# Two-layer hybrid backbone on one core: norm roots per token in columns, scaled tiles in PSUM, the convolution rounded inside the projection, and the first modulation weights fetched together

## The chip, the core and the metric

The kernel runs on 1 core of one Trainium2 chip. The metric is the device time of one execution, in microseconds; lower is better. The kernel before takes 1876.32 us (median of 3 runs, 1867.37 to 1876.82).

## What is computed

Two layers over 512 latent tokens (batch 1) and 256 context tokens, width 1024. Each sub-layer is normed before and after and modulated by `c` (context tokens by `c_ctx`):

```
mod   = silu(c) @ mod_w[layer] + mod_b[layer]       # shifts, scales and gates, 6 x 1024
h     = rms_norm(x, g_pre) * (1 + scale) + shift    # rms over the 1024 channels of a token
x     = x + gate * rms_norm(mixer(h), g_post)
layer 0: mixer = windowed attention and RWKV-7 heads, one input, one output projection; then MLP
layer 1: mixer = (gate_b * conv3(gate_c * u)) @ w_out, with gate_b, gate_c, u from h @ w_in; then MLP
MLP   = square(relu(h @ w1)) @ w2                   # hidden width 4096
rms_norm(y) = y * rsqrt(mean(y * y) + 1e-6) * g
```

## The kernel before, in words

Everything is float32 and kept transposed: 128 channels in the partitions, tokens along the free axis. A stream tensor such as `x` or `yb` is 8 tiles of 128 x 512 (`KT` = 8, `T` = 512).

**Dense products.** The weights come as a stream of 1 MB blocks (`A["w"]`, 256 output columns each), by SP into `raw[n % 2]`. A block is split in two rounded parts: `act_hi` (L190, ScalarE) or `dve_hi` (L197, VectorE) makes the high part, `pool_lo` (L203, GpSimd) the rest, and `pe_block` (L209) multiplies three of the four combinations with the likewise split input `h[0]`, `h[1]`: per output tile 8 k-tiles x 3 matmuls of 128 x 512. SP fetches block n + 2 when block n's split is done (`sp_next`, L182). `tile_done` and `tile_free` pass PSUM banks between PE and who empties them. `is_mod` and `nth` (L156, L159) count uses of a buffer.

**The start** (L264 to L400). Blocks 0 to 7 of the stream are the first modulation weights. SP fetches two, and each next one when a buffer has been used. In `modulation` (L321) PE has `cs` (silu of `c` and `c_ctx`, two columns) as the stationary operand and moves 256 weight columns, so the result is two rows; ScalarE copies the rows (L301) and PE transposes them into columns (L344). Between blocks 1 and 2, PE sums the squares of x and context over the partitions with a stationary matrix of ones (L336, L337), so the sum of a token stands in all 128 partitions, and root (L294, L295) and reciprocal (L362) are taken of 128 x 768. VectorE scales tiles (L374, L376), ScalarE shifts and rounds them (L310, L315), VectorE (even tiles, L387) and GpSimd (odd tiles, L398) make the low parts. GpSimd makes the low part of the first weight block (L396) in the middle of these.

**`norms`** (L1648) stands after each sub-layer, four times. `dense` (L1596) or `mlp` (L1775) leaves the squares of y summed over the k-tiles in `acc` (`SquareSum.add`, L1582) and `over_channels` (L1591) sums them over the partitions in one matmul. In the block: PE runs `keep_warm(6)` (matmuls without a use, L171), or in the second norm 32 one-column matmuls for late modulation columns (L1710). ScalarE takes the root (L1683), VectorE the reciprocal (L1730), scales y (L1733) and adds even tiles to x (L1736), GpSimd the odd ones (L1767). ScalarE squares x (L1681), PE sums (L1714), again root and reciprocal (L1741), and tiles of the next input are scaled (L1748), shifted (L1696, L1700), rounded (L1698) and their low parts made (L1758, L1772), while PE starts the first block on them (L1717). VectorE's first operation is the high part of a weight block (L1723). The last norm has no second half and sends x out tile by tile (L1689).

**The convolution** (L1929 to L1985). `dense` runs the 12 blocks of the input projection; ScalarE copies all 24 tiles out of PSUM (L1645). `convolution` (L1936) on VectorE multiplies u by gate_c (L1945), takes the three taps (L1946, L1948) and multiplies by gate_b (L1950), each step linked to the one before. Then a block of its own follows, in which ScalarE rounds the eight tiles (L1969), VectorE takes the residuals (L1978) and PE runs `keep_warm(5)` and the first block of the output projection (L1964). Engine order within a block is program order; blocks are separated by a barrier.

## Time and profile before

| | us |
|---|---|
| median of 3 runs | 1876.32 |
| lowest, highest run | 1867.37, 1876.82 |
| the profiled execution | 1864.56 |
| its span, first to last instruction | 1862.7 |
| its mean granted clock of TensorE | 0.948 |

The span is 1.9 us shorter than the execution. The profile names each engine (PE the matmuls, PEld its weight loads, DVE VectorE, ACT ScalarE, POOL GpSimd, SP the queue that fetches weights), the line in the kernel, and what an engine waited for. A float32 matmul shows as two records. Times in a timeline are from the span's start. [...]

### The profile page before, as it was taken

Reading aid. Unit: us, or ns where it says so; the run is one execution under the profiler, and the core shown is the slowest. Engines: PE = TensorE matmul, PEld = TensorE weight load, DVE = VectorE, ACT = ScalarE, POOL = GpSimd, SP = SyncE. Lnnn points to the kernel's source line nnn. Section 1 sums busy time; section 2 is a strip of 40 time slices with the busy share of each in tenths; the row PEclk is TensorE's granted clock in tenths of the full one; section 3 lists DMA queues with packets and bytes.
Section 4 is the critical chain, followed back from the end, with each engine's and each line's share of the span. In section 5 each row is a group of like instructions: output and inputs, shape, how many; then the busy total and the mean of one; then the engine's idle time right before and its main releaser. Section 6 shows DMA issues by size and latency. Waiting matters only on the chain. (4 is left out here: it accounts for less than half of the span.)

```text
span 1862.7 us, 35286 instructions
## 1 busy us (share of the span) xinstructions
PE 1652.6 (89%) x15302; PEld 1294.3 (69%) x15302; DVE 799.7 (43%) x1083; ACT 578.4 (31%) x830; POOL 888.3 (48%) x352
## 2 busy tenths in 40 slices
PE   6699978958898887688999999989988799999995
PEld 2388847646777776364888888858867378888884
DVE  1421257666776763666211112680085821212125
ACT  2333235345353331414322223132221331323220
POOL 0443201039869580424778878843423434444442
PEclk9899989979999998798999999979999899999997
DMA  5341100003222131111443443311212112232221
GB/s 225 113 146 46 67 1 1 0 1 116 82 84 97 60 126 48 51 68 48 158 156 136 151 142 135 135 46 68 90 68 91 45 68 91 94 110 90 90 90 45
DMA packets 23449, 161.89 MB, mean 87 GB/s; under 512 B 2592, under 2 KB 3232, under 8 KB 4640
## 3 DMA queue, kind: packets, MB, share of 16 engines
q1 hardware_dynamic: 21744, 153.96, 23.3%
q10 hardware_dynamic: 1584, 6.13, 0.8%
q8 instruction: 100, 1.64, 0.4%
q14 instruction: 21, 0.17, 0.0%
HBM read 157.98 MB, written 2.10 MB: 86 GB/s over the span
## 5 line engine op out<-in xcount | busy, mean ns | idle before, releaser
L206 POOL TENSOR_TENSOR v<-raw,v 128x2048 fp32r<-128x2048 f32 x80 | 374.9, 4687 | 422.7 <-ACT v L195 348.6
L222 PE MATMUL bank<-hm,v 128*128 128x512 f32 x2304 | 538.8, 395 | 21.0 <-DVE hm L1758 10.0
L222 PEld LDWEIGHTS bank<-hm,v 128*128 128x128 f32 x2304 | 438.2, 191 | 122.3 <-issue 17.2
L222 PE MATMUL bank<-hid,v 128*128 128x512 f32 x1536 | 349.5, 389 | 0.0
L222 PEld LDWEIGHTS bank<-hid,v 128*128 128x128 f32 x1536 | 288.3, 188 | 59.9
L195 ACT ACTIVATE v<-raw 128x2048 fp32r<-128x2048 f32 x73 | 139.9, 1916 | 418.8 <-PE bank L222 418.8
L222 PE MATMUL bank<-h,w 128*128 128x512 f32 (+1 forms) x792 | 153.7, 357 | 14.2 <-POOL w L206 11.2
L1887 DVE TENSOR_TENSOR bank<-bank,rl 128x512 f32<-128x512 f32 x64 | 44.8, 700 | 275.9 <-ACT rl L1866 275.9
L222 PEld LDWEIGHTS bank<-h,w 128*128 128x128 f32 x792 | 129.8, 190 | 38.4 <-issue 13.4
L890 POOL TENSOR_TENSOR raw<-raw,cs 128x2048 f32<-128x2048 f32 x24 | 89.9, 3745 | 43.0 <-DVE at L1335 43.0
L1901 DVE TENSOR_TENSOR yb<-bank,yb 128x512 f32<-128x512 f32 x48 | 33.2, 692 | 170.8 <-PE bank L222 170.6
L894 POOL TENSOR_TENSOR raw<-raw 128x1024 f32<-128x1024 f32 (+1 forms) x48 | 95.9, 1998 | 3.8
L206 POOL TENSOR_TENSOR w<-raw,w 128x2048 fp32r<-128x2048 f32 x11 | 51.5, 4685 | 86.7 <-ACT w L195 86.7
L646 POOL TENSOR_TENSOR kk<-kk,knorm x32 | 12.4, 389 | 155.2 <-DVE knorm L785 155.2
L175 PE MATMUL bank<-cst 128*128 128x512 f32 x132 | 66.4, 651 | 7.7 <-PEq L1599 4.8
L1866 ACT ACTIVATE rl<-bank 128x512 f32<-128x512 f32 x64 | 37.6, 588 | 93.9 <-PE bank L222 74.1
L222 PE MATMUL bank<-ho,wo 128*128 128x512 f32 x192 | 50.1, 422 | 15.5 <-POOL ho L1566 11.0
L503 DVE TENSOR_TENSOR nb<-pad 128x770 f32<-128x770 f32 (+1 forms) x15 | 15.6, 1038 | 107.1 <-ACT pad L474 107.1
L206 POOL TENSOR_TENSOR wo<-raw,wo 128x2048 fp32r<-128x2048 f32 x4 | 19.4, 4849 | 83.9 <-ACT wo L195 83.9
L1585 DVE TENSOR_TENSOR ysq<-yb 128x512 f32<-128x512 f32 x28 | 45.4, 1622 | 32.3 <-ACT yb L1645 31.7
L1811 POOL TENSOR_TENSOR mprod<-mraw,cs 128x2048 f32<-128x2048 f32 x16 | 57.9, 3620 | 0.1
L222 PEld LDWEIGHTS bank<-ho,wo 128*128 128x128 f32 x192 | 38.7, 205 | 27.2 <-issue 13.0
(277 smaller groups left out, 2304.8 us busy)
## 6 DMA issues: line engine op xcount, KB each, us to landing
raw<-w_in SPq DMA_DIRECT2D x127, 1024.0 KB, 4.7
mraw<-wm_in SPq DMA_DIRECT2D x16, 1024.0 KB, 4.8
xres<-x_in ACTq DMA_DIRECT2D x1, 2048.0 KB, 9.3
xres<-x_in SPq DMA_DIRECT2D x1, 2048.0 KB, 9.1
out_T<-xres ACTq DMA_DIRECT2D x8, 256.0 KB, 2.0
kk<-ctx_in ACTq DMA_DIRECT2D x1, 1024.0 KB, 13.9
csa<-csa_in SPq DMA_DIRECT2D x1, 960.0 KB, 4.6
cst<-cst_in ACTq DMA_DIRECT2D x1, 864.0 KB, 17.3
```

Source lines behind the costliest of these rows:

```text
L175: nc.tensor.matmul(out[:, 0:width], K("ones"), cst[:, 0:width], start=True, stop=True)
L195: nc.scalar.activation(W[0][n % 2][:], raw[n % 2][:], ACT.Copy).then_inc(hi_ready[n % 2], 1)
L206: nc.gpsimd.tensor_tensor(W[1][n % 2][:], raw[n % 2][:], W[0][n % 2][:].bitcast(F32), SUB)\
L222: last = nc.tensor.matmul(bank(b(s, m), 0, hi - lo), W[w][s][:, k, m * P:(m + 1) * P], H[h][:, k, lo:hi], start=(k == 0 and w == h == 0), ...
L503: link(nc.vector.tensor_tensor(nb[:, a:N + 2], pad[j % 2][:, a:N + 2], pad[j % 2][:, a + 2:N + 4], ADD))
L890: nc.gpsimd.tensor_tensor(r[:], r[:], cs[:, :, 0].unsqueeze(2).to_broadcast([P, KT, 256]), MUL)\
L894: nc.gpsimd.tensor_tensor(r[:, 0:w, :], r[:, 0:w, :], r[:, w:2 * w, :], ADD).then_inc(mprod_ready, 1)
L1585: nc.vector.tensor_tensor(self.acc[:] if t == 0 else self.sq[:], y, y, MUL).then_inc(self.ready, 1)
L1811: nc.gpsimd.tensor_tensor(mprod[:], mraw[:], cs[:, :, 0].unsqueeze(2).to_broadcast([P, KT, 256]), MUL).then_inc(mprod_ready, 1)
L1866: nc.scalar.activation(rl[t % 2][:], bank(2 * (n % 2) + m), ACT.Relu)\
L1887: nc.vector.tensor_tensor(sq[t % 2], bank(2 * (n % 2) + m), rl[t % 2][:], MUL)\
L1901: i = nc.vector.tensor_tensor(yb[:, c, :], o, yb[:, c, :], ADD)
```

## The change

1. **Roots per token in columns.** The squares become the stationary operand and one column of ones the moving one, so a token's sum stands in one partition: `token_sums`, one matmul for 128 tokens, one column. Root and reciprocal are taken of 4 (at the start 6) columns. `over_partitions` spreads the reciprocals: a column broadcast as the stationary operand times the identity, 128 columns. The per-tile sums are added by a `tensor_reduce`. The last tile's square isn't added to `acc` but summed by its own matmuls.
2. **Scaled tiles through PSUM.** The scalings read the spread reciprocals in PSUM and not a copy in SBUF; scaled y, and even tiles of the scaled x, are written to PSUM. All additions to x are VectorE's.
3. **The convolution rounded at once.** VectorE reads u from PSUM; ScalarE rounds tile k after a later tile's work in the same block, VectorE takes the residual; the split of the first two output blocks and PE's first output block move into the projection's block. The block between them and its `keep_warm(5)` are gone.
4. **First modulation weights fetched together.** They have a tensor of their own, `wm0`. Seven blocks are issued at once to places not yet in use, the eighth when the second has been used. Weights are the stationary operand and `cs` the two moving columns, so results are columns and no row copy or transpose is needed.

```diff
-    S_MOD0A, S_IN, S_MOD, S_OUT, S_MLP0, S_CIN, S_COUT, S_MLP1 = 0, 8, 19, 43, 47, 79, 91, 95
+    S_IN, S_MOD, S_OUT, S_MLP0, S_CIN, S_COUT, S_MLP1 = 0, 11, 35, 39, 71, 83, 87
+    LATE, EARLY = 16, 8
...
+    def token_sums(pe, src, out, start, stop, groups=TG):
+        for g in range(groups):
+            last = nc.tensor.matmul(out[:, g:g + 1], src[:, g * P:(g + 1) * P], K("ones", 0, 1), start=start, stop=stop)
+        return last
+    def over_partitions(pe, cols, out, groups=TG):
+        for g in range(groups):
+            last = nc.tensor.matmul(out[:, g * P:(g + 1) * P], cols[:, g:g + 1].to_broadcast([P, P]), K("ident"),
+                                    start=True, stop=True)
+        return last
...
+        early = [raw[i][:].rearrange("p k m -> p (k m)") for i in range(2)] \
+            + [t[:, 2048 * j:2048 * (j + 1)] for t, m in zip(flat, (2, 2, 1)) for j in range(m)]
+        early.append(early[1])
...
-                sp_load(sp, 0)
-                sp_load(sp, 1)
-                with sp.Fori(0, S_IN // 2) as turn:
-                    n = 2 * turn
-                    for s in range(2):
-                        sp_next(sp, s, n)
+                for n in range(EARLY - 1):
+                    sp.dma_start(early[n], A["wm0"][n]).then_inc(early_in[n], 16)
+                sp.wait_ge(early_used, 1)
+                sp_load(sp, S_IN)
+                sp.wait_ge(early_used, 2)
+                sp.dma_start(early[EARLY - 1], A["wm0"][EARLY - 1]).then_inc(early_in[EARLY - 1], 16)
+                sp.wait_ge(early_used, EARLY)
+                sp_load(sp, S_IN + 1)
                 sp_next(sp, S_IN)
...
-                nc.scalar.activation(rst[:, 0:C], bank(3, 0, C), ACT.Sqrt, bias=small[:, 0:1], scale=1.0 / D)
-                nc.scalar.activation(rst[:, C:N], bank(2), ACT.Sqrt, bias=small[:, 0:1], scale=1.0 / D)\
+                act.wait_ge(total_ready, 1)
+                nc.scalar.activation(rst[:, 0:GD], total, ACT.Sqrt, bias=small[:, 0:1], scale=1.0 / D)\
                     .then_inc(root_ready, 1)
...
                 def modulation(n):
-                    pe.wait_ge(raw_loaded[n % 2], 16 * (n // 2 + 1))
-                    at = (n % 2) * 256
-                    for k in range(KT):
-                        last = nc.tensor.matmul(bank(4 + n // 2, at, at + 256)[0:2], cs[:, k, :], raw[n % 2][:, k, :],
-                                                start=k == 0, stop=k == KT - 1)
-                    last.then_inc(mod_used[n % 2], 1)
+                    pe.wait_ge(early_in[n], 16)
+                    for m in range(2):
+                        at = 2 * (2 * n + m)
+                        for k in range(KT):
+                            last = nc.tensor.matmul(bank(1, at, at + 2),
+                                                    early[n][:, 256 * k + m * P:256 * k + (m + 1) * P], cs[:, k, :],
+                                                    start=k == 0, stop=k == KT - 1)
+                    last.then_inc(early_used, 1)
...
-                    nc.tensor.matmul(bank(2), K("ones"), sq[k % 2][:, C:N], start=k == 0, stop=k == KT - 1)
-                    nc.tensor.matmul(bank(3, 0, C), K("ones"), sq[k % 2][:, 0:C], start=k == 0, stop=k == KT - 1)\
+                    token_sums(pe, sq[k % 2], sums0[:, k * GD:(k + 1) * GD], True, True, GD)\
                         .then_inc(sq_used if k < KT - 1 else ssum_done, 1)
-                for n in range(2, S_IN):
+                for n in range(2, 6):
                     modulation(n)
-                for t in range(2 * S_IN):
-                    pe.wait_ge(row_copied, t // 4 + 1)
-                    last = nc.tensor.transpose(bank(1, 2 * t, 2 * t + 2), rows[:, t * P:(t + 1) * P],
-                                               K("ident", 0, 2)[0:2])
-                last.then_inc(col_done, 1)
+                pe.wait_ge(inv_ready, 1)
+                over_partitions(pe, rst[:, 0:GC], bank(2, 0, C), GC)
+                over_partitions(pe, rst[:, GC:GD], bank(3)).then_inc(rst_done, 1)
+                for n in range(6, EARLY):
+                    modulation(n)
                 keep_warm(6, bank(6))
...
         def over_channels(self, pe):
-            pe.wait_ge(self.ready, 2 * KT - 1)
-            nc.tensor.matmul(bank(6), K("ones"), self.acc[:], start=True, stop=True)
+            pe.wait_ge(self.ready, 2 * KT - 3)
+            token_sums(pe, self.acc, bank(6, 0, TG), True, True)
+            pe.wait_ge(self.ready, 2 * KT - 2)
+            token_sums(pe, self.sq, bank(6, TG, 2 * TG), True, True)
...
+            def scratch(k):
+                return hf[k % 4][:] if k % 2 else bank(k // 2 % 2)
...
                                 nc.tensor.matmul(bank(4, t, t + 1), late[:, t * P:(t + 1) * P], K("ones", 0, 1),
                                                  start=True, stop=True)
+                        pe.wait_ge(inv_ready, 1)
+                        over_partitions(pe, rcol[:, 0, :], bank(6)).then_inc(rst_done, 1)
+                        keep_warm(4, bank(5))
                         for k in range(KT):
                             pe.wait_ge(sq_ready, k + 1)
-                            nc.tensor.matmul(bank(7), K("ones"), sq[k % 2][:], start=k == 0, stop=k == KT - 1)\
+                            token_sums(pe, sq[k % 2], bank(4, TG * (k + 8), TG * (k + 9)), True, True)\
                                 .then_inc(sq_used, 1)
-                        keep_warm(5, bank(5))
+                            if k % 2:
+                                keep_warm(1, bank(5))
+                        keep_warm(1, bank(5))
+                        pe.wait_ge(inv_ready, 2)
+                        over_partitions(pe, rcol[:, 1, :], bank(7)).then_inc(rst_done, 1)
+                        keep_warm(3, bank(5))
                         pe_block(pe, n0, W, h, parts=one, ready=lambda k: (h_ready[k % 2], k // 2 + 1))
...
+                    dve.wait_ge(rst_done, 1)
+                    for k in range(KT):
+                        if k >= 2:
+                            dve.wait_ge(x_ready[k % 2], k // 2)
+                        nc.vector.scalar_tensor_tensor(bank(k % 2), yb[:, k, :], nsc[:, 2, k:k + 1], bank(6), MUL,
+                                                       MUL).then_inc(t_ready, 1)
+                        if k:
+                            dve.wait_ge(t_ready, k)
+                            nc.vector.tensor_tensor(x[:, k - 1, :], x[:, k - 1, :], bank((k - 1) % 2), ADD)\
+                                .then_inc(x_ready[(k - 1) % 2], 1)
...
-                        nc.vector.scalar_tensor_tensor(hf[k % 4][:], x[:, k, :], nsc[:, 3, k:k + 1], rst[1][:], MUL,
+                        nc.vector.scalar_tensor_tensor(scratch(k), x[:, k, :], nsc[:, 3, k:k + 1], bank(7), MUL,
                                                        MUL).then_inc(hf_ready, 1)
...
+            def residual(k):
+                dve.wait_ge(chi_ready, k + 1)
+                nc.vector.tensor_tensor(hc[1][:, k], conv[:, k, :], hc[0][:, k].bitcast(F32), SUB).then_inc(clo_ready, 1)
...
-                link(nc.vector.tensor_tensor(u[:, k, 1:T + 1], u[:, k, 1:T + 1], c, MUL))
+                link(nc.vector.tensor_tensor(u[:, k, 1:T + 1], bank(2 * (n % 2) + k % 2), c, MUL))
+                dve.sem_inc(tile_free[n % 2][k % 2], 1)
...
+                if k:
+                    residual(k - 1)
+            residual(KT - 1)
+        def rounded(act, t):
+            for k in range(KT):
+                if t == min(2 * KT + k + 1, 3 * KT - 1):
+                    act.wait_ge(c_ready, k + 1)
+                    nc.scalar.activation(hc[0][:, k], conv[:, k, :], ACT.Copy).then_inc(chi_ready, 1)
+        def projection(pe):
+            pe_block(pe, S_COUT, W, hc, parts=one, ready=lambda k: (clo_ready, k + 1))
...
+        dense(S_CIN, 12, lambda t: gates[:, t, :] if t < 2 * KT else None, W, h,
+              beside=convolution, following=projection, behind=rounded)
+        dense(S_COUT, 4, lambda t: yb[:, t, :], W, hc, SquareSum(st))
```

In the new norm the small scale factors are made before the high part of the weight block, and `tensor_reduce` opens VectorE's work; `dense` splits two blocks more when something follows (SP's and GpSimd's loops one turn longer).

## Rows read from the trace of the kernel before

**Rows 1.** The page: busy time, granted clock in 40 slices, costliest group, fetches.
```profile
PE 1652.6 (89%) x15302; PEld 1294.3 (69%) x15302; DVE 799.7 (43%) x1083; ACT 578.4 (31%) x830; POOL 888.3 (48%) x352
...
PEclk9899989979999998798999999979999899999997
...
L206 POOL TENSOR_TENSOR v<-raw,v 128x2048 fp32r<-128x2048 f32 x80 | 374.9, 4687 | 422.7 <-ACT v L195 348.6
...
raw<-w_in SPq DMA_DIRECT2D x127, 1024.0 KB, 4.7
```

**Rows 2.** Timeline of 0 to 95 us: start, duration, engine, line, operation, count, idle before.
```profile
13.96 9.42 PE L326 MATMUL bank<-raw,cs 128*2 128x256 f32 x32 [13.96 <-DMA raw<-w_in]
...
33.84 7.07 PE L326 MATMUL bank<-raw,cs 128*2 128x256 f32 x32
...
59.82 0.19 DVE L365 TENSOR_TENSOR mod<-bank,prm 128x32 f32<-128x32 f32 x1 [19.83 <-PE bank L344]
...
71.70 4.98 DVE L376 SCALAR_TENSOR_TENSOR vT<-xres,nsc,kk 128x512 f32<-128x512 f32 x1
...
85.41 6.42 PE L222 MATMUL bank<-h,w 128*128 128x512 f32 x27 [1.88 <-POOL h L398]
```

**Rows 3.** Timeline of the first norm block, 824 to 867 us.
```profile
824.97 1.13 PE L1594 MATMUL bank<-yacc,cst 128*128 128x512 f32 x2 [2.21 <-DVE yacc L1588]
...
827.56 7.08 PE L175 MATMUL bank<-cst 128*128 128x512 f32 x12 [1.46 <-PEq L165]
...
833.53 3.35 DVE L1730 RECIPROCAL nrst<-nrst 128x512 f32<-128x512 f32 x1
...
836.92 1.42 DVE L1733 SCALAR_TENSOR_TENSOR yb<-yb,nsc,nrst 128x512 f32<-128x512 f32 x2
...
854.87 2.08 DVE L1748 SCALAR_TENSOR_TENSOR nhf<-xres,nsc,nrst 128x512 f32<-128x512 f32 x3
...
865.78 1.34 POOL L1772 TENSOR_TENSOR hm<-nhf,hm 128x512 fp32r<-128x512 f32 x1 [0.35 <-ACT hm L1698]
```

**Rows 4.** Instructions on the norm's tiles: least, median, longest, in ns.
```profile
L1748 DVE SCALAR_TENSOR_TENSOR nhf<-xres,nsc,nrst x24: 736/745/1774, 854.9 to 1489.1; 128x512 f32<-128x512 f32 x24
...
L1700 ACT ACTIVATE hm<-nhf,mod x4: 707/715/722, 855.7 to 863.6; 128x512 fp32r<-128x512 f32 x4
```

**Rows 5.** Small matmuls on PE's timeline, then busy time by stretch with granted clock.
```profile
556.98 2.84 PE L1076 MATMUL bank<-cst,msum 128*128 128x1 f32 x24
...
1218.69 13.78 PE L1710 MATMUL bank<-cst,late 128*128 128x1 f32 x64 [1.47 <-PEq L165]
...
1213.00:1217.20 4.20, 1.32 (x3) 0.30 (x2) 2.81 (x4) 0.00 (x0) 0.19 (x1) 0.96 0.00 0
...
1225.00:1232.60 7.60, 7.60 (x37) 7.60 (x37) 7.57 (x7) 1.26 (x2) 1.78 (x2) 0.50 0.38 138
1232.60:1240.00 7.40, 7.40 (x12) 2.58 (x11) 7.40 (x8) 2.89 (x5) 4.81 (x3) 0.68 0.00 0
```

**Rows 6.** A product in the MLP (page), then the timeline around the convolution.
```profile
L1887 DVE TENSOR_TENSOR bank<-bank,rl 128x512 f32<-128x512 f32 x64 | 44.8, 700 | 275.9 <-ACT rl L1866 275.9
...
1366.47 5.21 DVE L1950 TENSOR_TENSOR gates<-gates 128x512 f32<-128x512 f32 x1
...
1392.48 13.63 DVE L1978 TENSOR_TENSOR hm<-gates,hm 128x512 fp32r<-128x512 f32 x8
...
1403.15 11.45 PE L222 MATMUL bank<-hm,v 128*128 128x512 f32 x42 [3.83 <-DVE hm L1978]
```

**Rows 7.** Timeline of the second and the third norm block.
```profile
1228.03 1.42 DVE L1733 SCALAR_TENSOR_TENSOR yb<-yb,nsc,nrst 128x512 f32<-128x512 f32 x2
...
1453.11 8.41 PE L175 MATMUL bank<-cst 128*128 128x512 f32 x12 [1.46 <-PEq L165]
```

**Rows 8.** Timeline of the last norm block.
```profile
1844.14 0.69 ACT L1683 ACTIVATE nrst<-bank,small 128x512 f32<-128x512 f32 x1 [25.16 <-PEq L165]
...
1848.33 1.42 DVE L1733 SCALAR_TENSOR_TENSOR yb<-yb,nsc,nrst 128x512 f32<-128x512 f32 x2
```

More of the change, by code:

```diff
@@ L1611, in _ @@
                         squares.add(dve, t)
+            ahead = following is not None
             @block.sync
             def _(sp):
-                with sp.Fori(0, nb // 2 - 1) as turn:
+                with sp.Fori(0, nb // 2 - 1 + ahead) as turn:
                     up = 2 * turn
@@ L1621, in _ @@
             def _(pool):
-                with pool.Fori(0, nb // 2 - 1) as turn:
+                with pool.Fori(0, nb // 2 - 1 + ahead) as turn:
                     up = 2 * turn
@@ L1635, in _ @@
                     squares.over_channels(pe)
+                if ahead:
+                    following(pe)
             @block.scalar
@@ L1642, in _ @@
                         act.wait_ge(tile_done[n % 2][m], nth(n))
-                        if m == 1 and j + 2 < nb:
+                        if m == 1 and (j + 2 < nb or ahead):
                             act_hi(act, n + 2, W)
-                        nc.scalar.activation(evac(2 * j + m), bank(2 * (n % 2) + m), ACT.Copy)\
-                            .then_inc(tile_free[n % 2][m], 1)
+                        if evac(2 * j + m) is not None:
+                            nc.scalar.activation(evac(2 * j + m), bank(2 * (n % 2) + m), ACT.Copy)\
+                                .then_inc(tile_free[n % 2][m], 1)
+                        if behind:
+                            behind(act, 2 * j + m)
     def norms(layer, g_post, gate_tile, g_pre=None, pre_layer=None, pre_tile=None, n0=None, late=None):
@@ L1764, in _ @@
                         pool_lo(pool, n0, W)
-                    for k in range(1, KT, 2):
-                        pool.wait_ge(t_ready, k + 1)
-                        nc.gpsimd.tensor_tensor(x[:, k, :], x[:, k, :], yb[:, k, :], ADD).then_inc(x_odd, 1)
                     if rounds == 2:
@@ L2023 @@
     w_in = np.concatenate([w_in[:, 0:512], w_in[:, 768:1280], w_in[:, 512:768], w_in[:, 1280:]], axis=1)
[L2024 removed]
+    stream = [blocks(w_in), blocks(v["mod_w"][0][:, 2 * D:]),
               blocks(v["mod_w"][1][:, :2 * D]), blocks(v["ab_w_out"][0])] + mlp(0) + \
```

143 lines of the change are left out of this document (64 added, 79 removed).

## The prediction

> **What bounds the kernel now.** I read the page first. PE is busy for nearly the whole span and its clock sits near full in most slices, with dips [rows 1]. So a microsecond is won where PE stands still for others, at the start, at the four norm blocks and around the convolution, or lost where PE itself gets more to do. I then read each of those stretches in order of time, and the granted clock in them.
>
> The start: eight blocks of modulation weights go through PE as 64 matmuls, or 128 pairs of a weight load and a matmul, 256 columns wide; 32 of them take 7.07 us at the full clock [rows 2]. They begin at 13.96 us, the sums of squares stand between them, and VectorE has the modulation at 59.82. From there the normed tiles are made until the first projection block's last pairs start at 85.41. In that stretch VectorE stands 4.98 us in one scaling that reads two SBUF tiles, while GpSimd makes the low weights [rows 2].
>
> A norm block: PE sums over partitions from 824.97, the block starts at 827.56, VectorE waits behind the low weights until 833.53, spends 3.35 us on a reciprocal of 128x512, scales from 836.92, and the same again before it makes the layer's input from 854.87; GpSimd starts the last tile of it at 865.78 [rows 3]. Such a scaling takes 736 ns at the least and 1774 at the most [rows 4]: the long ones run beside a GpSimd operation.
>
> **The price that decides.** A matmul with one or two moving columns costs its weight load. [...] 24 pairs took 2.84 us with the clock full [rows 5], 0.118 us each. [...]
>
> **Start, part by part.** The weights are now the stationary operand: 8 blocks x 16 matmuls = 256 pairs. The sums per token are 8 x 6 matmuls = 96 pairs, in place of wide ones. Spreading the reciprocals over partitions is 6 matmuls = 12 pairs. All 364 stand on PE's queue ahead of the modulation's result. PE begins them after 14 us of idling, and in the kernel before the first 32 pairs took 9.42 us where later ones took 7.07 [rows 2], so I take the lower level from the first on; nothing wide comes until keep_warm. 364 x 0.215 = 78.4 us, from 13.96 to 92.4. VectorE's modulation is then at 92.5 and not 59.82: +32.7. At the full clock it is 364 x 0.118 = 43.1, to 57.1: -2.7. These are the ends; the low clock is the nearer row. The early fetch hides nothing: seven blocks go out at once, but PE has them in 6.9 us each and DMA brings 1 MB in 4.7 us [rows 1]; the eighth waits for the second to be used, some 27 us, and is needed last. SP's wait before the second projection block is late by as much, and that block is wanted 14 us later still. The transposes and row copies go.
>
> The scalings now read their second factor from PSUM. VectorE with one operand in PSUM isn't held by GpSimd: the products in the MLP keep a mean of 0.70 us beside it, where a product of two SBUF tiles took 5.21 us beside GpSimd [rows 6]. So the 4.98 us stall goes; what is late next is the residual of tile 4, which still reads two SBUF tiles and waits for the low weights. I follow the tiles through: the last one ready 4.7 us earlier relative to the start, PE's first block 4.5 us. Bounds 0 and -7. Start: +32.7 - 4.5 = **+28.2**.
>
> **Norm blocks.** Four have a last square in place of square, addition and sum: the addition of 0.69 us goes from the path, four column sums replace one wide one: -0.7 each.
>
> To the first scaling. Small column operations cost some 0.2 us (0.19 [rows 2]), and the small scale factors come before the copy that starts GpSimd, so VectorE is ready 2 us into the block. But the spread over partitions is queued on PE behind keep_warm, 7.08 us [rows 3] or 8.41 [rows 7], and costs 8 pairs, about 1.2 us. Scaling then starts 8.3 us into the block, against 9.4: -1.1; in the third norm 9.6: +0.2. In the second norm it is queued behind the 32 late matmuls, 13.78 us, and costs 1.7 at the low clock: start at 15.7 us, against 1228.03 - 1218.69 = 9.3 [rows 5, 7]: **+6.3**. These three sum to +5.4.
>
> From the first scaling to the first input tile: 854.87 - 836.92 = 17.95 us now [rows 3]. VectorE takes over GpSimd's four additions: 16 operations x 0.75 = 12.0 us, as long as before. Then a square, the sums of the last tile, two keep_warm matmuls (0.86 each at full clock), the spread: 16.8 at the full clock, -1.1. Behind it stands the clock again. Beside the sums PE has only one wide matmul per two tiles, so in 3.0 us. If it falls in the middle, two tiles cost 16 x 0.215 + 1.7 = 5.1 us against VectorE's 3.0, PE becomes the bound, and I get 24.3: +6.3. The clock fell once after a last wide stretch and one lone wide matmul [rows 5], which resembles this; but each norm starts it high. I take the middle, +2.6 each, with both ends for the range.
>
> Making the input: VectorE no longer stands beside GpSimd (736 to 1774 ns [rows 4]); ScalarE's chain, eight shifts of 0.72 us [rows 4] and four copies hardly shorter, then bounds it with the last tile's low part: 11.1 against 867.1 - 854.87 = 12.3 us: -1.2.
>
> Sum over three: 3 x (-0.7 + 2.6 - 1.2) + 5.4 = **+7.5**. Ends: -3.6 and +18.6.
>
> Last norm: no keep_warm ahead. Root and reciprocal took 1848.33 - 1844.14 = 4.2 us [rows 8]; now three column operations and a spread at the low clock, 3.0. With the sum: **-1.9**. Between -3 and -1.
>
> **Convolution.** Now PE waits through a block boundary, a copy and eight differences that take 13.63 us behind GpSimd; it gets its last tile's work at 1403.15 and ends at 1414.6 [rows 6]. After the change the rounding runs beside the projection and PE goes on into the output block. But VectorE's chain per tile grows to 4.3 us, GpSimd makes two more blocks of low weights in that stretch (4.69 us each [rows 1], once per two tiles), and a chain of two-SBUF operations can't pass it. Two tiles need 7.2 us of such operations out of 10.9 - 4.7 = 6.2 free ones. I follow it tile by tile: VectorE ends at 1401.5 and PE near 1408.5. **-6.0**; ends -12 (no backlog) and -3.
>
> **Sum**: 28.2 + 7.5 - 1.9 - 6.0 = **+27.8 us**. The profiled execution took 1864.56 us (span 1862.7), so 1892.4 there. The three runs stand at 1867.37, 1876.32 and 1876.82, the profiled one 11.8 below their median: added to the lowest it is 1895, to the median 1904. I give 1899.
>
> **Rivals.** (a) The forecast's mechanism with the clock high in all norm passes: 28.2 - 3.6 - 7.9 = +16.7, 1884 to 1893. For it: the clock is up when each pass starts. (b) With the clock falling in all three: +39, 1906 to 1915. For it: one wide matmul in 3.0 us. [...] (d) The convolution gains its full 12 us and more: 6 less on any of these. (e) Not what it says: the columns are computed, but their gain hides behind keep_warm and the late matmuls; that is already in the sum.
>
> **Chances.** Forecast with mixed clocks 0.38, (a) 0.24, (b) 0.22, (c) 0.12, anything else 0.04. About 0.5% (9.4 us) is what a measurement of this kernel can tell from no change. Of (c) most is faster by less than that or near it: faster 0.10. Same 0.15: part of (c), and (a) beside a lucky convolution. Slower 0.75. The range 1876 to 1917 takes in (a), (b) and the ends of the convolution, and leaves (c) out.
>
> **What would show it.** The modulation's last pair at about 92 us, 0.21 us a pair; if it is near 57 the forecast falls with its largest term. The first scaling of the second norm about 16 us into its block, behind the late matmuls. Granted clock 0.5 somewhere in the norms' square sums, with ScalarE waiting for PE there. Scalings all near 0.75 us. The output projection starting right behind the last gate tile, PE waiting in it for the residuals. Any of the start's pairs at 0.118 us or the modulation before 65 us would make me wrong in sign.

## The result, and the profile after

The change makes the kernel slower: 1904.5 us (median of 4 runs, 1902.11 to 1909.06) against 1871.84 us for the kernel before (4 runs, the three given above and one at 1866.05), a ratio of 1.0183 with a 95% interval of 1.0148 to 1.0218. The forecast was 1899 in 1876 to 1917. The profiled execution took 1906.83 us, its span 1905.1.

The page of the profile after, to be held against [rows 1]: PE is busy 73 us more, VectorE and GpSimd less, and the clock's slices look much the same.

```profile
PE 1725.7 (91%) x15778; PEld 1404.0 (74%) x15778; DVE 744.9 (39%) x1102; ACT 570.0 (30%) x818; POOL 854.7 (45%) x336
...
PEclk9989989997899999788999999979998799999998
```

The page doesn't say where. A table by stage does: each stage ends where the next block's first instruction, of whichever engine, starts behind a barrier (in a timeline, the rows with `<-PEq L165`). "Middle" is attention, recurrence and the projection behind them, whose instructions the change leaves as they were. All in us, from one profiled execution each:

```
              start  proj.  middle  norm1  mlp0   norm2  conv   out   norm3  mlp1   last
before        92.81 146.29 588.44  47.99 343.14  47.28 149.28  37.86  48.09 342.96 18.56
after        121.27 146.31 601.97  48.81 341.87  53.97 144.02  37.60  50.98 341.94 16.36
difference   +28.46  +0.02 +13.53  +0.82  -1.27  +6.69  -5.26  -0.26  +2.89  -1.02 -2.20
```

Outside the middle the differences sum to +28.9 us. The middle's +13.5 is taken up further down.

The start, timeline of PE with two rows of VectorE, against [rows 2]:

```profile
13.92 13.78 PE L346 MATMUL bank<-cs,raw 128*128 128x2 f32 x64 [13.92 <-DMA raw<-wm_in]
27.56 20.62 PE L183 MATMUL bank<-cst,kk 128*128 128x1 f32 x96
...
75.35 2.91 PE L189 MATMUL bank<-cst,kk 128*128 128x128 f32 x12
78.05 6.83 PE L346 MATMUL bank<-cs,att_buf 128*128 128x2 f32 x32
84.74 6.97 PE L346 MATMUL bank<-cs,raw 128*128 128x2 f32 x32
91.56 7.00 PE L175 MATMUL bank<-cst 128*128 128x512 f32 x12
```
```profile
91.74 0.19 DVE L387 TENSOR_TENSOR mod<-bank,prm 128x32 f32<-128x32 f32 x1 [41.41 <-PE bank L346]
...
102.71 6.08 DVE L411 SCALAR_TENSOR_TENSOR h<-mixed_in,mod,h 128x256 fp32r<-128x256 f32 x2 [0.67 <-ACT h L329]
```

Read the column of counts first: a record here is one weight load with its matmul, the prediction's "pair", and 64 of them in 13.78 us are 0.215 us each, block after block, with no idle time between. VectorE waits 41 us for the last of them. The 4.98 us scaling of [rows 2] is gone, and the residual at 102.71 now stands 6.08 us in its place, behind GpSimd's low weights (4.54 us from 101.75).

The second and third norm, PE and then VectorE:

```profile
1260.24 13.78 PE L1753 MATMUL bank<-cst,late 128*128 128x1 f32 x64 [1.68 <-PEq L165]
1273.88 2.06 PE L189 MATMUL bank<-cst,nrcol 128*128 128x128 f32 x8
...
1507.99 1.92 PE L183 MATMUL bank<-cst,nsq 128*128 128x1 f32 x16
1509.77 1.10 PE L175 MATMUL bank<-cst 128*128 128x512 f32 x2
1510.71 2.85 PE L183 MATMUL bank<-cst,nsq 128*128 128x1 f32 x16
1513.41 2.05 PE L175 MATMUL bank<-cst 128*128 128x512 f32 x2
1515.26 3.41 PE L183 MATMUL bank<-cst,nsq 128*128 128x1 f32 x16
```
```profile
1275.97 1.41 DVE L1787 SCALAR_TENSOR_TENSOR bank<-yb,nsc,bank 128x512 f32<-128x512 f32 x2 [14.08 <-PE bank L189]
...
1504.75 1.42 DVE L1787 SCALAR_TENSOR_TENSOR bank<-yb,nsc,bank 128x512 f32<-128x512 f32 x2 [7.27 <-PE bank L189]
...
1528.87 0.76 DVE L1811 SCALAR_TENSOR_TENSOR bank<-xres,nsc,bank 128x512 f32<-128x512 f32 x1 [4.30 <-PE bank L189]
```

In the third norm two tiles' sums (16 records) go from 1.92 to 3.41 us, the wide matmul behind them from 1.10 to 2.05. The windows of the third norm give the clock beside it (seventh value after the stretch: PEclk):

```profile
1503.00:1510.00 7.00, 7.00 (x35) 4.62 (x34) 5.14 (x8) 1.71 (x3) 0.00 (x0) 1.00 0.43 152
1510.00:1514.00 4.00, 4.00 (x19) 3.41 (x19) 3.89 (x7) 1.75 (x4) 0.00 (x0) 0.67 0.00 0
1514.00:1523.00 9.00, 9.00 (x33) 7.04 (x32) 2.77 (x4) 1.58 (x3) 4.60 (x1) 0.50 0.07 13
```

PE is busy in every microsecond of it and the clock falls all the same, from 1.00 to 0.67 and 0.50. In the convolution VectorE's chain runs beside GpSimd (4.67 us from 1403.78, 4.63 from 1437.28), where two operations that otherwise take 1.54 us together take 5.9, and PE waits for its residuals (compare [rows 6]):

```profile
1403.07 5.94 DVE L2018 SCALAR_TENSOR_TENSOR gates<-u,prm,gates 128x512 f32<-128x512 f32 x2
...
1436.55 5.91 DVE L2018 SCALAR_TENSOR_TENSOR gates<-u,prm,gates 128x512 f32<-128x512 f32 x2
```
```profile
1443.84 1.65 PE L237 MATMUL bank<-hc,v 128*128 128x512 f32 x3 [6.08 <-DVE hc L2003]
1447.98 9.60 PE L237 MATMUL bank<-hc,v 128*128 128x512 f32 x30 [2.49 <-DVE hc L2003]
```

### The profile page after: what moved, and what is told of

Same layout as the page of the kernel before. It is cut to its first block and busy times, and to the rows that moved or that the text cites. A ratio compares the mean times of both kernels' runs of the same rounds, so it can differ in the third digit from the quotient of the medians.

```text
span 1905.1 us, 36206 instructions
## 1 busy us (share of the span) xinstructions
PE 1725.7 (91%) x15778; PEld 1404.0 (74%) x15778; DVE 744.9 (39%) x1102; ACT 570.0 (30%) x818; POOL 854.7 (45%) x336
## 5 line engine op out<-in xcount | busy, mean ns | idle before, releaser
L237 PE MATMUL bank<-hm,v 128*128 128x512 f32 x2112 | 484.8, 390 | 9.2 <-PEq L165 4.3
L237 PEld LDWEIGHTS bank<-hm,v 128*128 128x128 f32 x2112 | 395.2, 188 | 99.1 <-POOL hm L1832 9.4
L237 PEld LDWEIGHTS bank<-h,w 128*128 128x128 f32 x792 | 130.5, 191 | 32.7 <-issue 10.0
L175 PE MATMUL bank<-cst 128*128 128x512 f32 x164 | 93.2, 710 | 3.4 <-PEq L165 3.4
L237 PE MATMUL bank<-ho,wo 128*128 128x512 f32 x192 | 48.9, 415 | 16.1 <-POOL ho L1590 11.0
L175 PEld LDWEIGHTS bank<-cst 128*128 128x128 f32 x164 | 34.6, 227 | 37.4 <-issue 37.2
L221 POOL TENSOR_TENSOR wo<-raw,wo 128x2048 fp32r<-128x2048 f32 x4 | 19.3, 4833 | 86.1 <-ACT wo L210 86.1
```

The costliest lines, as they stand in the source:

```text
L175: nc.tensor.matmul(out[:, 0:width], K("ones"), cst[:, 0:width], start=True, stop=True)
L221: nc.gpsimd.tensor_tensor(W[1][n % 2][:], raw[n % 2][:], W[0][n % 2][:].bitcast(F32), SUB)\
L237: last = nc.tensor.matmul(bank(b(s, m), 0, hi - lo), W[w][s][:, k, m * P:(m + 1) * P], H[h][:, k, lo:hi], start=(k == 0 and w == h == 0), ...
```

## Experiments: which part costs

**All but the start's part.** The weights' fetch, the modulation and the sums of the start stay as before the change (`early[n]` and `wm0` gone, `raw[n % 2]` back); norms and convolution are as after it.

> The change without its part at the start (modulation weights, sums of squares, scalings there as before); norms and convolution as changed. By the clock theory of the start the +28.5 us that the start costs go away and the rest stays: against the kernel before -12 to -2 us, with the modulation on VectorE at about 60 us and not 91.7. If the 13.5 us that the middle (attention and the recurrence) took longer in the changed kernel's profile are an effect of the start's part, they go too and this is faster than the kernel before by some 7 us; if they come and go from execution to execution, or belong to the other parts, they may stay in its profile. Rival: the norms and the convolution carry the loss; then this stays 20 us or more slower.

Measured: 1873.92 us (10 runs) against 1870.29, ratio 1.0019 (0.9996 to 1.0041). Its stages are start 92.0, norms 48.9, 56.7 and 50.9, convolution 143.8, last 16.3. So whether the rest of the change wins or loses can't be told. In the profile the norms give away 13.1 us and convolution and last norm save 7.7. The expected -12 to -2 us was missed, and so was the rival's 20 us slower; the second norm alone took 9.4 us more than before.

**The start's part alone.** Everything from `norms` on is as before.

> The start's part alone on the kernel before. By the clock theory +28 us at the start: modulation on VectorE at 91.7 us; nothing else differs, so about 1.5% slower than before. If the middle's 13.5 us follow from the start's part, +42. Rival: the start's loss hides behind something later, then it is near the kernel before.

Measured: 1901.61 us against 1870.29, ratio 1.0181 (1.0148 to 1.0214), as large as that of the whole change. The start took 117.6 us. That is 3.7 us less than in the kernel after, and the timeline says why: the 32 records behind the 128-column spread took 3.71 us here and 6.83 there, 0.116 against 0.213 us each. So the same instructions took two times in two executions. The granted clock reads 0.99 here from 77.52 to 81.1 us and 0.50 from 82 to 86; in the kernel after it reads 1.00 there, and no change of it is recorded before 101 us.

**Is it the clock at the start?** Wide matmuls ahead of the small ones:

```diff
+                pe.wait_ge(early_in[0], 16)
+                for _ in range(6):
+                    nc.tensor.matmul(bank(5), early[0][:, 0:P], early[0][:, 0:512], start=True, stop=True)
                 modulation(0)
```

> The changed kernel with six 512-column matmuls ahead of the start's small ones. They take some 7 to 8 us. Clock theory: the first pairs behind them take 0.118 us and not 0.215, in steps that show the two levels; whether the clock then holds through 364 small pairs is open: if it holds, 43 us instead of 78, so -27 us; if it falls as soon as only small ones run, a few us are won and the six lose them, -2 to +6. Rival, the load itself takes 0.215 us for these operands at any clock: no pair gets faster, +7.

Timeline of PE, then the granted clock:

```profile
20.74 10.36 PE L346 MATMUL bank<-cs,raw 128*128 128x2 f32 x64
30.96 20.62 PE L183 MATMUL bank<-cst,kk 128*128 128x1 f32 x96
...
78.75 2.91 PE L189 MATMUL bank<-cst,kk 128*128 128x128 f32 x12
81.45 4.08 PE L346 MATMUL bank<-cs,att_buf 128*128 128x2 f32 x32
```
```profile
22.00:25.00 3.00, 3.00 (x27) 3.00 (x26) 0.00 (x0) 0.00 (x0) 0.00 (x0) 0.89 1.01 421
25.00:28.00 3.00, 3.00 (x16) 3.00 (x16) 0.00 (x0) 0.00 (x0) 0.00 (x0) 0.50 1.02 423
```

27 records in three microseconds at 0.89, 16 in the next three at 0.50: the small ones took 0.11 us each while the clock was high and 0.19 behind, and it fell under them. So the rival, 0.215 us at any clock, is out, and the branch "a few us are won and the six lose them" held: 1908.84 us, ratio 1.0202 (1.0182 to 1.0222). The wide ones put off the first block by 6.8 us, it gained 3.4, and the 32 records behind the 128-column spread gained 2.8 more (4.08 against 6.83); the start ends at 121.5 us against 121.3 after the change.

**Wide ones in between.** The same, with one more wide matmul within each block, after each tile's square sums and after blocks 2 to 5:

```diff
                         for k in range(KT):
                             last = nc.tensor.matmul(bank(1, at, at + 2), ...
+                        if m == 0:
+                            wide(1, early[n])
```

> The kernel after the change, with six 512-column matmuls ahead of the start's modulation and one more between its halves, after each square sum and after each block. If the 364 small pairs are slow (0.215 us) only because the clock falls during them, every pair now takes about 0.118 us and the modulation stands on VectorE near 83 us in place of 91.6: 8 us less than the kernel after the change. If pairs stay at 0.215 us, the added wide matmuls make it 10 to 20 us longer.

The second expectation held, and by more than its 10 to 20 us: 1935.22 us, ratio 1.0359 (1.0288 to 1.043), the start 157.5 us. From 26 us on the rows alternate like this:

```profile
26.01 2.05 PE L355 MATMUL bank<-raw 128*128 128x512 f32 x2
27.86 3.41 PE L346 MATMUL bank<-cs,raw 128*128 128x2 f32 x16
31.13 2.05 PE L355 MATMUL bank<-raw 128*128 128x512 f32 x2
32.98 3.41 PE L346 MATMUL bank<-cs,raw 128*128 128x2 f32 x16
```

A wide one stands between every 16 small ones (12 in the square sums), and the records keep these lengths per matmul until the 128-column spread at 111 us, at a granted clock of 0.50 from 26 to 60 us and from 60 to 111. That the pairs are slow where the clock is low stands (the first 16 took 1.84 us at 1.00, later ones 3.41 at 0.50); that wide matmuls at this spacing hold it at the upper level fell. They only cost their time.

**Rows again for the products.** The early fetch and the column sums stay; `cs` is the stationary operand and 256 weight columns move, with the row copies and transposes of before:

```diff
-                    for m in range(2):
-                        at = 2 * (2 * n + m)
-                        for k in range(KT):
-                            last = nc.tensor.matmul(bank(1, at, at + 2),
-                                                    early[n][:, 256 * k + m * P:256 * k + (m + 1) * P], cs[:, k, :],
+                    at = (n % 2) * 256
+                    for k in range(KT):
+                        last = nc.tensor.matmul(bank(4 + n // 2, at, at + 256)[0:2], cs[:, k, :],
+                                                early[n][:, 256 * k:256 * (k + 1)], start=k == 0, stop=k == KT - 1)
```

> The kernel after the change, with the early modulation's products as rows (the activations stationary, 256 weight columns moving), copied by ScalarE and turned by transposes as before the change; the early fetch and the column sums stay. Theory: the start's loss is the 256 small pairs of the products, and without them the start is 25 to 40 us shorter than after the change (85 to 96 us to the first gate in place of 121.3). Rival: the start's loss is in the column sums or the order of the fetches: less than 10 us shorter.

Measured: 1883.19 us (10 runs), ratio 1.0082 (1.0052 to 1.0113), the start 97.1 us: 24.2 us shorter than after the change, just under the 25 that the theory set, and far over the rival's 10. What is left against before, 4.3 us, has its rows too. The square sums in columns took 18.50 us where the wide ones took 10.5 (23.31 to 33.84 in the kernel before), and the next two blocks 9.23 in place of 7.07, with the granted clock at 0.50 up to 46 us and at 0.95 to 1.00 behind. The spread costs 1.6, the waits for weights of 1.85 and 1.53 us are gone, and from the transposes to the end of the stage it took 30.7 us in place of 34.3.

```profile
13.88 9.52 PE L352 MATMUL bank<-raw,cs 128*2 128x256 f32 x32 [13.88 <-DMA raw<-wm_in]
23.33 18.50 PE L183 MATMUL bank<-cst,kk 128*128 128x1 f32 x96
41.76 9.23 PE L352 MATMUL bank<-yb,cs 128*2 128x256 f32 x32
50.84 7.07 PE L352 MATMUL bank<-mixed_in,cs 128*2 128x256 f32 x32
```

## Experiments: the norms

**The spread ahead of the late matmuls**, in the second norm, with wide ones before and between:

```diff
-                            for t in range(2 * LATE):
-                                nc.tensor.matmul(bank(4, t, t + 1), late[:, t * P:(t + 1) * P], K("ones", 0, 1),
...
+                            keep_warm(4, bank(5))
                         pe.wait_ge(inv_ready, 1)
                         over_partitions(pe, rcol[:, 0, :], bank(6)).then_inc(rst_done, 1)
-                        keep_warm(4, bank(5))
...
+                            for t in range(2 * LATE):
+                                nc.tensor.matmul(bank(4, t, t + 1), late[:, t * P:(t + 1) * P], K("ones", 0, 1),
...
+                                if t % 8 == 7:
+                                    keep_warm(1, bank(5))
```

> The kernel after the change, with the second norm's spread of the roots ahead of its 32 late matmuls, and wide matmuls before and between those. Theory: the first scaling waited for the late matmuls (15.7 us into the block against 8.0 and 8.9 in the other norms), and the second norm then is 6 to 8 us shorter (46 to 48 us against 54.0). Rival: its end is set by the clock fallen later in the norm, and the late matmuls only move: within 2 us of the kernel after the change.

Both expectations missed: 1912.67 us, ratio 1.024 (1.0178 to 1.0302), and the second norm took 60.7 us, 6.7 more than after the change. The first scaling did start 7.1 us into the block (1263.46), as the theory wanted; but the late matmuls now stand ahead of the square sums, and the clock fell while they ran (1.00 from 1266 to 1270 us, 0.57 from 1271.2 to 1274.1, 0.50 behind):

```profile
1271.20 3.01 PE L1759 MATMUL bank<-cst,late 128*128 128x1 f32 x16
1274.07 2.05 PE L175 MATMUL bank<-cst 128*128 128x512 f32 x2
1275.92 3.41 PE L183 MATMUL bank<-cst,nsq 128*128 128x1 f32 x16
```

The input's first scaling came at 1299.60, 43.2 us into the block (36.5 after the change). So the first scaling did wait for the late matmuls on PE's queue, but to bring it forward didn't shorten the block: the eight tiles' sums at the low clock cost more (3.41 us for two tiles at 0.50, where after the change three of the four pairs of tiles took 1.84 at 1.00). The test isn't clean, since four more wide matmuls stand in the block than after the change.

**A wide matmul behind every tile's sums** in place of every second, and two fewer ahead of the sums:

```diff
-                        keep_warm(4, bank(5))
+                        keep_warm(2, bank(5))
...
-                            if k % 2:
+                            if k < KT - 1:
                                 keep_warm(1, bank(5))
-                        keep_warm(1, bank(5))
```

> The kernel after the change, with one wide matmul behind every tile's sums in the norms in place of every second. Theory: the clock falls in the norms because almost only small matmuls run there, and from first scaling to first input tile (22.2, 20.8 and 24.1 us) it then takes about 17 us each, up to 16 us less in all. Rival: the clock falls all the same, or the wide matmuls cost what they give back: within 3 us of the kernel after the change.

1899.52 us, ratio 1.0144 (1.0078 to 1.021), 5 us below the kernel after, but their intervals overlap. The norms took 55.2, 52.5 and 44.9 us against 48.8, 54.0 and 51.0: +6.3, -1.5 and -6.1. From first scaling to first input tile it took 28.6, 19.3 and 19.0 us, none the 17 expected, and only the first is worse than after the change (22.2, 20.8, 24.1). First and third norm run the same code, and differ by 10 us. The first norm, then the third:

```profile
879.78 1.72 PE L175 MATMUL bank<-cst 128*128 128x512 f32 x2
881.29 1.71 PE L183 MATMUL bank<-cst,nsq 128*128 128x1 f32 x8
882.86 2.05 PE L175 MATMUL bank<-cst 128*128 128x512 f32 x2
...
1508.80 1.10 PE L175 MATMUL bank<-cst 128*128 128x512 f32 x2
1509.75 0.95 PE L183 MATMUL bank<-cst,nsq 128*128 128x1 f32 x8
1510.56 1.10 PE L175 MATMUL bank<-cst 128*128 128x512 f32 x2
```

With the clock held (1.00 from 1507.89 to 1521.2 us), a tile takes 1.75 us on PE and the third norm beats that of before (48.1 us); with it fallen (0.50 from 882.86 to 900), 3.4 us, and each wide matmul added costs 1.85. In the profiled execution of this kernel the clock held through the sums in two norms (1.00 in the second as well, from 1282.9 to 1296.1) and fell in one. What decides it stays open.

## Experiments: the untouched middle

The middle took 601.97 us where it had taken 588.44, with the same instructions; some of its tiles now lie together in the two larger ones that the early fetch uses. In the slower one a scan of VectorE lasted 5.02 us beside GpSimd's modulation products, and PE then waited 4.40 us for VectorE; in a second execution of the same kernel (the last fence) that scan took 1.84, the only one of eight that differs by over 1 us:

```profile
487.92 5.02 DVE L1335 TENSOR_TENSOR_SCAN at<-cst,at 128x768 f32<-128x768 f32 x1
```
```profile
493.84 1.35 PE L1035 MATMUL bank<-xres 64*64 64x64 f32 x48 [4.40 <-DVE xres L1411]
```
```profile
490.73 1.84 DVE L1335 TENSOR_TENSOR_SCAN at<-cst,at 128x768 f32<-128x768 f32 x1
```

Four runs ask whether this belongs to the change. The two kernels once more:

> The kernel before, profiled a second time, for its stage between the start's projections and the first norm, which the change does not touch and which took 588.4 us in its first profile, 589.3 with the old start and 592 to 602 in seven kernels with the new one. Theory: it varies between executions with the phase between VectorE's scans and GpSimd's products, and a second execution differs from 588.4 us by several us. Rival: the new start lengthens it, and it is within 1 us of 588.4 us again.

> The kernel after the change, profiled a second time, for the same stage, 602.0 us in its first profile. Theory that it varies with the execution: several us off 602.0 us. Rival that the new start sets it: within 1 us of 602.0 us. The clock's falls in the norms are looked at as well: if they depend on the execution, first scaling to first input tile differs from 22.2, 20.8 and 24.1 us.

The kernel before took 588.36 us again (execution 1863.92), the kernel after 597.63 (1903.01): the first of the theory's two tests missed, the second hit. In that second profiled execution the norms of the kernel after took 47.6, 54.0 and 51.0 us, and from first scaling to first input tile 21.0, 20.9 and 24.1: the clock fell in all three again (0.50 from 886, 1288 and 1511 us), in the second and third as in the first profile, and the first norm came out 1.2 us better.

The merged tiles alone, with the start as before:

```diff
-    vT = sb(mix, "vT", [P, PAIRS, N])
-    lora = sb(mix, "lora", [P, 2, N])
-    gT = sb(mix, "gT", [P, T])
+    mixed_in = sb(mix, "mixed_in", [P, (PAIRS + 2) * N + T])
+    vT = mixed_in[:, 0:PAIRS * N].rearrange("p (a n) -> p a n", n=N)
...
-    csa = sb(att_in, "csa", [P, NCSA])
-    kvT = sb(att_in, "kvT", [P, 2, N])
+    att_buf = sb(att_in, "att_buf", [P, NCSA + 2 * N])
```

> The kernel before with nothing but the two merged tiles (mixed_in for vT, lora and gT; att_buf for csa and kvT). For the stage in the middle, 588.4 us in both profiles of before, 602.0 and 597.6 in those of after: if where its tiles lie sets its time, it is over 591 us here and the whole 3 to 13 us longer than before; if not, it is within 1 us of 588.4 and the time is that of before.

Its middle took 602.73 us, all other stages within 1.2 us of before's; yet over 10 runs the kernel takes 1874.93 against 1869.62, ratio 1.0023 (0.9996 to 1.005). By its letter the branch of the layout held (over 591 us, the whole 3 to 13 us longer), but only in the profile clearly: that alone would have said +14 us, while the ratio of the runs says 4 us and its interval takes in none and 9.

The start made longer by wide matmuls, nothing else:

```diff
+                keep_warm(31, bank(0))
                 for t in range(2 * S_IN):
                     pe.wait_ge(row_copied, t // 4 + 1)
```

> The kernel before with 31 wide matmuls ahead of the start's transposes: the start is some 28 us longer and nothing else is changed. If the middle stage depends on when it starts (the clock's changes, or whatever else does not move with the program), it is over 591 us here, and the whole 31 to 41 us longer than before, as with the change; if not, it is within 1 us of 588.4 us and the whole 28 us longer.

1896.42 us against 1876.25, ratio 1.0112 (1.0076 to 1.0147): 20.2 us, less than the 26.4 us by which its start is longer in the profiles. Its middle took 593.4, over 591, but the whole grew by less than either branch said: undecided.

Together: the middle took between 588 and 603 us in fourteen profiled executions, and the kernel before ranges from 1859.55 to 1883.57 us over its runs, with both its profiled executions (1864.56, 1863.92) near the lower end. (The expectation gives 592 as the least with the new start; that of warm_mixed is 587.9.) The scans don't explain this spread: the eight together took 17.8 us in the first profile of before and 17.0 in layout_only, whose middle is the longest. What differs is in the recurrence, the longest block of the middle, and there the granted clock goes with the time: over the fourteen from 0.94 at 351 us to 0.88 at 367, while VectorE's busy time shows no such order. Before, after, layout_only (the value before the last two is PEclk):

```profile
393.72:744.79 351.07, 281.82 (x9368) 237.11 (x9369) 225.90 (x298) 131.81 (x216) 234.99 (x120) 0.94 0.24 81
422.03:788.08 366.05, 291.65 (x9369) 245.51 (x9369) 237.41 (x298) 132.15 (x216) 233.86 (x120) 0.91 0.22 78
392.64:760.02 367.38, 299.87 (x9369) 252.12 (x9369) 226.99 (x298) 132.24 (x216) 232.87 (x120) 0.88 0.22 78
```

The runs of the kernel before show the same: those under 1865 us have a mean clock of 0.946 to 0.952, those over 1878 one of 0.936 to 0.942. Whether the lower clock makes the time longer or PE's waits make the clock lower, these numbers don't say.

How much of the +13.5 us belongs to the change? The medians differ by 32.7 us, of which the stages outside the middle make 28.9, so some 4 us are left. Another way, on the assumption that an execution's distance from its kernel's median lies wholly in the middle: a median run's middle is 588.4 + 7.3 = 595.7 us before (median 1871.84) and 602.0 - 2.3 = 599.7 after. The same working gives 594.8 for old_start, 599.7 for the merged tiles, 593.9 for the delayed start, and 590 to 602 for the kernels with the new start. These overlap, and the rest of the +13.5 us would be where the two profiled executions happened to lie. Against that stands the layout as a rival that isn't ruled out: with the tiles apart the middle took 588.4, 588.4, 589.3 and 593.4 us in profiled executions, with them merged 587.9 to 602.7, over 595 in eight of ten. It isn't settled.

## A version that beats both

What the stages showed to gain, put together: the early fetch, with products and square sums of the start in the forms they had before; the start's reciprocals written to PSUM; norms 1 and 2 as before; norm 3 in columns with a wide matmul behind every tile; last norm and convolution as changed.

```diff
-                link(nc.vector.reciprocal(rst, rst))
+                nc.vector.reciprocal(bank(2, 0, C), rst[:, 0:C])
+                link(nc.vector.reciprocal(bank(3), rst[:, C:N]))
```

> What the runs so far show to gain, alone: the early fetch, with the modulation's products and the start's square sums as rows as before the change, reciprocals into PSUM for the start's scalings; norms 1 and 2 as before the change; norm 3 in columns with a wide matmul behind every tile's sums; last norm and convolution as after the change. Theory, from the stages: start 4 us shorter than before the change (88 to 90 us), norms 1 and 2 as before (48.0, 47.3), norm 3 3.2 us shorter (44.9), convolution 5.3 us shorter (144.0), last norm 2.2 us shorter: 1853 to 1861 us, 0.6 to 1.0 per cent faster than before. Rival: the stage in the middle grows with the early fetch, and it comes out within 0.3 per cent of before.

1853.34 us (6 runs, 1848.13 to 1857.43) against 1872.08, ratio 0.9907 (0.9881 to 0.9933). Start 84.5 us, 8.4 shorter than before and better than the 4 I had counted: the DMA waits of 1.85 and 1.53 us between the weight blocks are gone, the first block took 8.61 us in place of 9.42, and from the last transpose to the end of the stage it took 3.4 us less; the scalings, now reading PSUM, took 0.74 us at the most, where three had taken 2.01, 4.98 and 2.32. Norms 48.1, 47.6 and 45.5, convolution 144.0, last 16.3, the middle 591.7. The parts weren't run one by one, so their shares are known from the profile's stages alone.

```profile
32.80 7.07 PE L353 MATMUL bank<-yb,cs 128*2 128x256 f32 x32
39.70 7.07 PE L353 MATMUL bank<-mixed_in,cs 128*2 128x256 f32 x32
46.61 3.62 PE L353 MATMUL bank<-att_buf,cs 128*2 128x256 f32 x16
```

## Why the prediction was right, term by term

**The start**, predicted +28.2, measured +28.5, from two terms that each missed by about 1 us and cancelled: modulation later by 31.9 us (foretold 32.7), what follows it shorter by 3.5 (foretold 4.5). Modulation foretold on VectorE at 92.5 us, seen at 91.74; 0.215 us a pair foretold and seen; the stall of the scaling gone and the residual of tile 4 late in its place, as said. rows_early gives the products' share, 24.2 us of it, and the column sums' 8 us (18.5 against 10.5). The 0.215 us of the predicted sum is the time of the 64 records in [rows 5], 13.78 us at a granted clock of 0.50; the first 64 after the change took the same. Rival (c), all 364 pairs of the start at the full clock's 0.118 us (43.1 us in place of 78.4, in the whole 1860 to 1869, and near no change at 0.14 us a pair, with the modulation at 65 us), is refuted: a pair took some 0.215 us in all but 32 of the 364 in start_only and in all of them after the change, and in warm_once the clock fell under them behind six wide ones (0.89, then 0.50). A pair took 0.116 to 0.118 us at a granted clock of 0.99 to 1.00 (32 in start_only, 24 in [rows 5]) and 0.215 at 0.50 (64 in the second norm, 13.78 us again), so its time went with the clock.

**To the first scaling**, predicted 8.3, 15.7 and 9.6 us into the block: 8.0 (877.57 - 869.55), 15.7 (1275.97 - 1260.24) and 8.9 (1504.75 - 1495.82).

**First scaling to first input tile**, predicted 20.5 us each, midway between a clock that holds (16.8) and one that falls halfway (24.3): 22.2, 20.8 and 24.1. Before, it took 17.95, 18.41 and 17.94, so this is the term that was sized too low, +4.3 on the mean and not +2.6. The clock fell in all three (0.50 from 890, 1291 and 1514 us), so there the rival (b) described it and the middle did not; in the first two it fell late enough to cost less than (b)'s full price. norm_keep shows the other side: 19.0 us in the third norm (1524.15 - 1505.17), where the clock held at 1.00; not 16.8, since there PE's added wide matmuls set 1.75 us a tile where VectorE needs 1.38.

**Making the input**, predicted -1.2 each with 11.1 us: 10.1 in the first norm (from 899.81 to 909.94). It gave back part of what the clock took.

**The three norms together**: the stages gave +10.4 us. The prediction's +7.5 isn't the number to hold against it, since it has in it three times -0.7 for the last tile's sums, and those stand ahead of the norm's block, in the stage before; without them it is +9.6. Those -0.7 came about as foretold: from the last tile in `yb` to the block 4.20 us in place of 4.89 ahead of the second norm (1256.03 to 1260.23, before 1213.78 to 1218.67) and 4.18 in place of 4.75 ahead of the third.

**Last norm**: -2.2 in its own stage, where -1.2 was foretold, the other -0.7 of the -1.9 being again in the stage before. **Convolution**: -5.3, predicted -6.0; VectorE's chain falls behind through rows of 5.94, 4.39, 5.16 and 5.91 us (the first and the last are two operations each), and PE ends at 1457.6, 143.4 us into the stage, where 142.6 was foretold (1408.5 - 1265.95). The MLPs gave -1.3 and -1.0, foretold -0.7 each by the last tile's sums. In the second profiled execution mlp0 stood at +0.4, so it varies by more than that; mlp1 stood at -1.0 again.

**The sum**: +28.5 against +28.9 outside the middle (+27.8 with the first norm's -0.7, which falls into the middle). The middle I had at zero: +13.5 in the profile, some 4 by the runs. That is where 1904.5 differs from 1899. The base of the sum was luck: I took 1899 between 1895 and 1904, from the lowest of three runs and from their median, without a reason for that place, and 1871.84, the median of before with its fourth run, plus 27.8 is 1899.6. With the base of 1876.32 the forecast would have been 1904 and would have looked exact, with the middle still at zero.

## What to carry to other kernels

Putting a small vector into columns made root and reciprocal cheap here (0.17 us for a reciprocal of 128x4 in place of 3.35 for 128x512) and PE dear: each pair of a 128x128 weight load and a narrow matmul took 0.118 or 0.215 us, so count the loads and take the slow figure for long rows of them; the fast one was seen in short stretches that began at the upper clock, and wide matmuls in between didn't hold it reliably (0.50 from 26 to 111 us in warm_mixed, 1.00 in two norms of norm_keep and 0.50 in one). Before a stage that didn't change is blamed or explained, take its profile twice, compare with the spread of the runs and look at its granted clock. A change with four parts deserves a kernel for each: here the start's early fetch, PSUM scalings, convolution, last norm and a third norm with more wide matmuls were together worth 1%, under column products that cost more.

## What the runs showed of the hardware

PE was busy without a gap and the clock stayed at 0.50: at the start of warm_mixed it alternated 12 or 16 small matmul records with a wide matmul, busy for 34.00 us of the 34 from 26 to 60 and 51.00 of the 51 from 60 to 111, at 0.50 in both. In norm_keep eight small records and a wide matmul alternated: the clock stayed at 1.00 through the sums of the third norm (1507.89 to 1521.2 us) and fell in those of the first (1.00 from 877 to 878.9, 0.61 from 879.8 to 881.3, 0.50 from 882.86 to 900), and in the third it fell right behind them (0.50 from 1522 to 1524 us). Twelve records of 128 columns at the start were followed by records of 0.115 to 0.128 us in three executions (start_only, warm_once and warm_mixed, with the clock at 0.99, 0.88 and 1.00) and by records of 0.213 us in four (both of the kernel after, norm_order, norm_keep, with no change of the clock recorded up to there). What tells these apart stays open.

Ahead of the first recorded change of the clock the profile shows 1.00 even where a pair takes 0.215 us: in the kernel after 1.00 from 13.92 to 100 us. Behind a recorded change such pairs stand at 0.50 (in warm_once from 40 to 78 us, 180 records in 38.00 us). That the clock was low at the start of the kernel after as well is the author's reading of the durations; no record shows it. The eight scans of VectorE with the same operands took 1.73 to 5.08 us over the fourteen profiles: in the kernel after the two from 426.29 us took 1.73 and 1.76 with GpSimd idle, the one at 487.92 took 5.02 beside GpSimd's product of 3.61 us, and in the second execution that one took 1.84, beside GpSimd's work as well. And the time of one kernel goes with its mean granted clock from execution to execution: the kernel before from 1859.55 us at 0.949 to 1883.57 us at 0.938.
